# Hybrid GLA/attention layer on 8 cores: first TensorE passes in another order, gate and state products in fewer passes, queries evicted ahead of the scan

### What does this kernel compute?

```python
x = x + 0.5 * swiglu(rmsnorm(x), w_ffn1_in, w_ffn1_out)          # d_ff 2816
gq, gk, gv, gr, glr, sq, sk, sv, ga, gb = split(rmsnorm(x) @ w_in)
# branch A: gated linear attention, 4 heads, dk 128, dv 256, gate rank 16
logit = glr @ w_gate_up + b_gate                                  # (T,16) @ (16,512)
la = log_sigmoid(logit) / 16
b = cumsum(la)                                                    # the scan
o = A @ v + (q * exp(b)) @ S                                      # A: causal, decayed q k
S_new = exp(b_last) * S + (k * exp(b_last - b)).T @ v
o_gla = rmsnorm(o, gla_norm) * silu(gr)
# branch B: 16 heads over a window of 128 keys and the own chunk, with sinks
m = sigmoid(ga) * (o_gla @ w_branch_gla) + sigmoid(gb) * (o_swa @ w_branch_swa)
x = x + m @ w_out
x = x + 0.5 * swiglu(rmsnorm(x), w_ffn2_in, w_ffn2_out)
y = rmsnorm(x, norm_final)
# outputs: y, S_new and the newest 128 keys and values, of the prompt and of the sample
```

### What was edited?

- `first_blocks`: the passes with the low weights are placed between those of the high ones, instead of all at the end; one warm-up product fewer. The low part of unit 0, which a negative list index had put on GpSimd, is made by VectorE, as that of unit 1 already was.
- The gate block (`GLR`) holds, in 96 columns, three copies of the 16 high and 16 low gate columns side by side, so two passes replace three; its eviction writes high and low parts, and the logit product (`LG`) against a stacked, split `gup` is one float32r pass. `gup` comes with the weight unit, not by a DMA of its own.
- The state of the prompt and of the sample, of which a core needs only one, share one tile: one product instead of two with the state, one instead of two for its growth, with masks from the table.
- `SQ` units move ahead of the scan steps (`LA`), and the own keys `kg` are read from PSUM instead of being copied from `gk`.

Parts of the diff that only place tiles, declare semaphores or rearrange the host's arrays are left out.

```diff
--- before.py
+++ after.py
...
@@ -92,8 +93,8 @@
 
     u("GLR0", ("RS", 0), "SK0", "SV0", ("XI", 0))
     u("GK0", ("XI", 1), ("VK", 0), ("LG", 0), "SQ0.0", ("SP", 0), "SQ0.1", "SQ0.2")
-    u("GK1", ("LA", 0), ("LG", 1), "SQ0.3", ("DE", 0), ("SP", 1), "SQ1.0", "SQ1.1", ("QT", 0), ("KD", 0))
-    u("GK2", ("LA", 1), ("LG", 2), "SQ1.2", ("DE", 1), ("SP", 2), ("PT", 0), "SQ1.3", "GQ0.0", ("QT", 1), ("KD", 1))
+    u("GK1", "SQ0.3", ("LA", 0), ("LG", 1), ("DE", 0), ("SP", 1), "SQ1.0", ("QT", 0), "SQ1.1", ("KD", 0))
+    u("GK2", "SQ1.2", "SQ1.3", ("LA", 1), ("LG", 2), ("DE", 1), ("SP", 2), ("PT", 0), "GQ0.0", ("QT", 1), ("KD", 1))
     u("GK3", ("LA", 2), ("LG", 3), "GQ0.1", ("DE", 2), ("SP", 3), ("PT", 1), ("SC", 0), "GQ0.2", ("SC", 1), ("EX", 0),
       "GQ0.3", ("KD", 2))
     u("GV0", ("PR", 0), ("GT", 0), "GR0.0", ("EX", 1), ("AV", 0), ("LA", 3), ("PT", 2), ("SC", 2), "GR0.1", ("DE", 3),
...
@@ -231,7 +232,7 @@
 RAW, RAW_GROWN = 4, (4, 3, 2, 2)
 WPARTS, WPARTS_LATE = 4, 2
 AHEAD, AHEAD_LATE, AHEAD_DVE = 3, 5, 3
-FIRST, WARM = 5, 8
+FIRST, WARM = 5, 7
 
 
 def slots(grow, none=()):
@@ -264,7 +265,7 @@
 
 def low_on_pool(u):
 
-    return 2 <= u < U_LATE or (u < U_F2I and "." not in MIX_UNITS[u - U_MIX])
+    return 2 <= u < U_LATE or (U_LATE <= u < U_F2I and "." not in MIX_UNITS[u - U_MIX])
 
 
 LOW_RANK = [sum(low_on_pool(v) == low_on_pool(u) and v not in NATIVE for v in range(u + 1)) for u in range(N_UNITS)]
...
@@ -523,7 +524,22 @@
 
             if 2 * KF <= u < U_MIX:
                 return FO_SPLIT[(u - 2 * KF) % len(FO_SPLIT)][1] * P
+            if u == U_MIX:
+                return KD * GRANK + GH * GDK
             return UC
+
+        def gate_columns(w, u):
+
+            return w[:, 0:KD * 3 * 2 * GRANK].rearrange("p (k c i r) -> p k c i r", k=KD, c=3, i=2)
+
+        def gate_raw(u):
+
+            r = raw[RAW_SLOT[u][0]][:, 0:KD * GRANK].rearrange("p (k r) -> p k r", k=KD)
+            return r.unsqueeze(2).broadcast_to([P, KD, 3, GRANK])
+
+        def gate_up_raw(u):
+
+            return raw[RAW_SLOT[u][0]][0:3 * 2 * GRANK, KD * GRANK:KD * GRANK + GH * GDK]
 
         def halves(x, f, late):
 
...
@@ -578,13 +594,21 @@
             for q in range(NB):
                 sp.wait_ge(s_y, q + 1)
                 sp.dma_start(o_y[:, q * BC:(q + 1) * BC], xt[:, q * BC:(q + 1) * BC]).then_inc(s_out, 16)
-            sp.wait_ge(s_out, 16 * (8 + NB))
+            sp.wait_ge(s_out, 16 * (7 + NB))
 
         @block.gpsimd
         def _(pool):
 
             for u in range(N_UNITS):
-                if low_on_pool(u) and u not in NATIVE:
+                if u == U_MIX:
+                    gate = gate_columns(parts(u)[0], u)
+                    pool.wait_ge(s_wH, SPLIT_RANK[u])
+                    pool.tensor_tensor(gate[:, :, :, 1], gate_raw(u), gate[:, :, :, 0].bitcast(F32), ALU.subtract
+                                       ).then_inc(s_gate_low, 1)
+                    pool.wait_ge(s_gate_low, 1)
+                    pool.tensor_tensor(gup[:, :], gate_up_raw(u), gup[:, :].bitcast(F32), ALU.subtract
+                                       ).then_inc(s_low_pool, 1)
+                elif low_on_pool(u) and u not in NATIVE:
                     n = unit_cols(u)
                     high, low = parts(u)
...
@@ -676,10 +700,18 @@
                 for i in range(WARM):
                     mm(norm_bank[:, :], fs[:, 0:P], fs[:, :])
 
-                def lows_of_x(k):
+                def low_of_x(k):
                     pe.wait_ge(s_h, k + 1)
                     for u in range(2):
-                        mm(banks[u][:, :], parts(u)[0][:, k * P:(k + 1) * P], hL[:, k], start=False, stop=False)
+                        m = mm(banks[u][:, :], parts(u)[0][:, k * P:(k + 1) * P], hL[:, k], start=False,
+                               stop=(k == KD - 1))
+                        if k == KD - 1:
+                            m.then_inc(s_unit, 1)
+
+                def low_of_w(u, k):
+                    if k == 0:
+                        pe.wait_ge(*parted(u))
+                    mm(banks[u][:, :], parts(u)[1][:, k * P:(k + 1) * P], hH[:, k], start=False, stop=False)
 
                 for k in range(KD):
                     pe.wait_ge(s_high, k + 1)
@@ -687,17 +719,17 @@
                         if k == 0:
                             pe.wait_ge(s_wH, SPLIT_RANK[u])
                         mm(banks[u][:, :], parts(u)[0][:, k * P:(k + 1) * P], hH[:, k], start=(k == 0), stop=False)
+                    if k >= 1:
+                        low_of_w(0, k - 1)
                     if k >= 2:
-                        lows_of_x(k - 2)
+                        low_of_w(1, k - 2)
+                    if k >= 3:
+                        low_of_x(k - 3)
+                low_of_w(0, KD - 1)
                 for k in (KD - 2, KD - 1):
-                    lows_of_x(k)
-
-                for u in range(2):
-                    pe.wait_ge(*parted(u))
-                    for k in range(KD):
-                        m = mm(banks[u][:, :], parts(u)[1][:, k * P:(k + 1) * P], hH[:, k], start=False,
-                               stop=(k == KD - 1))
-                    m.then_inc(s_unit, 1)
+                    low_of_w(1, k)
+                for k in range(KD - 3, KD):
+                    low_of_x(k)
 
             for kind, name, units, b in STEPS:
                 if kind == "F1I":
@@ -712,11 +744,20 @@
                     full_block(b, units, hidH, hidL, FO_SPLIT, (s_hid, 0))
                 elif kind == "NM":
                     pass
+                elif kind == "GLR":
+
+                    out = bank_free(b)
+                    u, rows = units[0], 3 * 2 * GRANK
+                    pe.wait_ge(*parted(u))
+                    for k in range(KD):
+                        pe.wait_ge(s_h, KD + k + 1)
+                        gate = parts(u)[0][:, k * rows:(k + 1) * rows]
+                        mm(out[0:rows, :], gate, hH[:, k], start=(k == 0), stop=False)
+                        m = mm(out[0:rows, :], gate, hL[:, k], start=False, stop=(k == KD - 1))
+                    m.then_inc(s_unit, 1)
+                    norm(1)
                 elif kind in FULL:
-
-                    full_block(b, units, hH, hL, ready=(s_h, KD) if kind == "GLR" else None)
-                    if kind == "GLR":
-                        norm(1)
+                    full_block(b, units, hH, hL)
                 elif kind in WINDOWED:
                     window_block(b, units[0])
                 elif kind in PARTED:
@@ -774,8 +815,7 @@
                 elif kind == "LG":
 
                     pe.wait_ge(*emptied("GLR", 0))
-                    pe.wait_ge(s_mixin, 16 * 4)
-                    mm(bank_free(b)[:, :], gup[:, name * P:(name + 1) * P], glr[0:GRANK, :]).then_inc(s_att, 1)
+                    mm(bank_free(b)[:, :], gup[:, name * P:(name + 1) * P], glr[:, :]).then_inc(s_att, 1)
                 elif kind == "PT":
 
                     pe.wait_ge(s_kd, name + 1)
@@ -868,15 +908,12 @@
                     pe.wait_ge(*emptied("KT", 0))
                     pe.wait_ge(*emptied("VT", 2 * name + 1, 2))
                     pe.wait_ge(*emptied("PS", name))
-                    pe.wait_ge(s_state, 16)
                     v = gvo[0:NO, name * GDV:(name + 1) * GDV]
                     out = bank_free(b)
                     mm(out[0:NO, 0:GDV], A[0:NO, name, :], v, stop=False)
-                    mm(out[0:NO, 0:GDV], qebo[:, name], state_o[:, name], start=False, stop=False)
-                    mm(out[0:NO, 0:GDV], qebs[:, name], state_s[:, name], start=False)
+                    mm(out[0:NO, 0:GDV], qeq[:, name], state[:, name], start=False)
                     out = bank_free(b + 1)
-                    mm(out[:, 0:GDV], kdTo[0:NO, name], v)
-                    mm(out[:, GDV:2 * GDV], kdTs[0:NO, name], v).then_inc(s_att, 1)
+                    mm(out[:, 0:GDV], kdTo[0:NO, name], v).then_inc(s_att, 1)
 
         @block.scalar
         def _(act):
@@ -902,6 +939,12 @@
                 elif s >= WPARTS:
 
                     act.wait_ge(s_unit, U_LAST_FULL + 1)
+                if u == U_MIX:
+                    act.activation(gate_columns(wH[s], u)[:, :, :, 0], gate_raw(u), ACT.Copy)
+                    rows = slice(2 * 2 * GRANK, 3 * 2 * GRANK)
+                    act.wait_ge(s_gate_zero, 1)
+                    act.activation(gup[rows, :], gate_up_raw(u)[rows], ACT.Copy).then_inc(s_wH, 1)
+                    return
                 act.activation(wH[s][:, 0:n], raw[RAW_SLOT[u][0]][:, 0:n], ACT.Copy).then_inc(s_wH, 1)
 
             def square(n, k):
@@ -975,9 +1018,8 @@
                     all_rstd(1)
 
                     act.wait_ge(s_unit, U_MIX)
-                    act.dma_start(gup[:, :], gate_up).then_inc(s_mixin, 16)
                     act.dma_start(cvc[:, :], cache_v).then_inc(s_mixin, 16)
-                    act.dma_start(state_s[:, :, :], state_in).then_inc(s_state, 16)
```

(99 more changed lines are left out.)

8 lines of the change are left out of this document (3 added, 5 removed).

### What does the profiler show before the change?

How to read it: one execution, slowest core, us unless ns; L and a number is a source line. 1 busy time by engine, 2 the same in 40 slices (tenths; PEclk the granted TensorE clock), 3 DMA queues, 4 the chain that set the end, 5 groups by cost and what they waited for, 6 DMA issues and landing times.

```text
span 729.8 us, 7959 instructions; the slowest of 8 cores (724.5 to 729.8 us)
## 1 busy us (share of the span) xinstructions
PE 705.6 (97%) x2993; PEld 514.7 (71%) x2993; DVE 410.8 (56%) x621; ACT 246.6 (34%) x312; POOL 240.6 (33%) x103
## 2 busy tenths in 40 slices
PE   7899999999999999999999998999999999999995
PEld 4688888888888888888888655777766645566663
DVE  4596645546546441121116476787952587798795
ACT  5442222222222213121222234343221334755574
POOL 1356444444544444434443443444332000000000
PEclk9999999999999999999999999999999999999999
DMA  8423332223223223332333345553767399999992
GB/s 273 138 86 116 98 104 88 90 92 108 86 88 112 80 80 104 85 104 79 109 97 120 131 144 161 157 144 87 231 184 222 93 313 326 343 318 341 319 339 97
DMA packets 33078, 114.69 MB, mean 157 GB/s; under 512 B 4352, under 2 KB 4960, under 8 KB 33040
## 3 DMA queue, kind: packets, MB, share of 16 engines
q1 hardware_dynamic: 30752, 110.00, 48.1%
q10 hardware_dynamic: 2288, 4.18, 2.0%
HBM read 112.56 MB, written 1.70 MB: 157 GB/s over the span
## 4 chain that ended last, share of the span: by engine, by line
PE 73%; DMA 13%; DVE 9%; ACT 2%; issue 2%; ACTq 0%; POOL 0%; SPq 0%; DVEq 0%
PE bank L597 71%; DMA raw<-f 10%; DMA raw<-mix 2%; DVE hL L1122 1%; DVE wL L1068 1%; DMA raw<-f1i 1%; DVE A L1407 1%; ACT wH L905 1%; DVE kg L1112 0%; PE bank L825 0%; PE bank L663 0%; DVE osHL L1059 0%; DVE gb L1295 0%; DVE kst_s L1059 0%; POOL wL L591 0%
## 5 line engine op out<-in xcount | busy, mean ns | idle before, releaser
L591 POOL TENSOR_TENSOR wL<-raw,wH 128x1024 fp32r<-128x1024 f32 (+1 forms) x99 | 240.4, 2432 | 313.6 <-ACT wH L905 313.5
L905 ACT ACTIVATE wH<-raw 128x1024 fp32r<-128x1024 f32 (+1 forms) x168 | 174.5, 1045 | 241.0 <-PE bank L597 127.3
L597 PE MATMUL bank<-hH,wH 128*128 128x512 f32 (+1 forms) x472 | 186.3, 398 | 0.3 <-POOL wL L591 0.3
L597 PE MATMUL bank<-hL,wH 128*128 128x512 f32 (+1 forms) x472 | 183.4, 391 | 2.7 <-DVE hL L1122 2.7
L597 PE MATMUL bank<-hH,wL 128*128 128x512 f32 (+1 forms) x472 | 182.0, 391 | 0.0
L597 PEld LDWEIGHTS bank<-hL,wH 128*128 128x128 f32 x472 | 88.4, 188 | 25.0 <-DVE hL L1122 3.5
L597 PEld LDWEIGHTS bank<-hH,wH 128*128 128x128 f32 x472 | 88.6, 188 | 23.3 <-issue 2.5
L597 PEld LDWEIGHTS bank<-hH,wL 128*128 128x128 f32 x472 | 88.5, 188 | 21.0
L1068 DVE TENSOR_TENSOR wL<-raw,wH 128x1024 fp32r<-128x1024 f32 x69 | 82.6, 1223 | 16.5 <-ACT wH L905 15.4
L597 PE MATMUL bank<-wH,hO 128*96 128x512 f32 x204 | 70.6, 427 | 1.1 <-DVE wL L1068 0.5
L597 PE MATMUL bank<-hidH,wH 128*128 128x512 f32 x176 | 69.5, 395 | 0.0
(11 more groups left out here) (241 smaller groups left out, 691.3 us busy)
## 6 DMA issues: line engine op xcount, KB each, us to landing
raw<-mix SPq DMA_DIRECT2D x75, 512.0 KB, 6.1
raw<-f SPq DMA_DIRECT2D x66, 512.0 KB, 17.7
raw<-f1i SPq DMA_DIRECT2D x44, 512.0 KB, 3.4
raw<-f1o SPq DMA_DIRECT2D x16, 448.0 KB, 3.3
raw<-f1o SPq DMA_DIRECT2D x8, 512.0 KB, 3.5
xT<-x ACTq DMA_DIRECT2D x2, 512.0 KB, 7.3
xT<-x SPq DMA_DIRECT2D x2, 512.0 KB, 11.7
tab<-table ACTq DMA_DIRECT2D x1, 626.5 KB, 7.5
```

Of the source, the lines that this page charges most:

```text
L591: pool.tensor_tensor(low[:, 0:n], raw[RAW_SLOT[u][0]][:, 0:n], high[:, 0:n].bitcast(F32), ALU.subtract).then_inc(s_low_pool, 1)
L597: return pe.matmul(out, lhsT, rhs, start=start, stop=stop, skip_group_check=True)
L905: act.activation(wH[s][:, 0:n], raw[RAW_SLOT[u][0]][:, 0:n], ACT.Copy).then_inc(s_wH, 1)
```

### How long did it take before?

| | before |
|---|---|
| time, median of 3 runs | 733.98 us (733.65 to 734.39) |
| the profiled execution | 731.63 us; span of its slowest core 729.8 us |
| spans of the 8 cores | 724.5 to 729.8 us, granted clock 0.995 to 0.999 |
| PE busy | 705.6 us (97%) |
| DVE / ACT / POOL busy | 410.8 / 246.6 / 240.6 us |
| PE / DVE busy in 380 to 430 us | 48.90 / 27.29 us |
| PE / DVE busy in 430 to 480 us | 47.38 / 36.79 us |
| PE / DVE busy in 500 to 550 us | 48.90 / 33.11 us |
| DMA share in 50 to 280, 500 to 550, 600 to 729 us | 0.31, 0.67, 0.91 |

### What was expected?

TensorE was taken to bound the start, mixing stage and state products; 3.5 + 1.9 + 2.6 + 2.5 + 2.5 - 4 = 9 us won gave 725.0 us, range 721.0 to 730.5.

### Faster or slower?

About level: a run takes 0.36% less time than it did.

The changed kernel takes 730.96 us (median of 10 runs, 729.14 to 732.42) against 733.88 us of the kernel before (10 runs on the same chip): a ratio of 0.9964, 95% interval 0.9948 to 0.9980. That is 2.9 us faster, where 9 us were forecast and the range ended at 730.5 us. The profiled execution took 729.14 us, with spans of 721.2 to 727.3 us on the eight cores. In the session of the first four experiments every timed execution had one die at a lower clock (in the traces 0.81 from about 590 us on, on some cores also for 4 to 15 us earlier), so of those four only the traces up to 590 us are used, and no time is given.

A forecast was written before the change was run, and what follows sets the result against it.

The forecast's parts named there:

- all three places: The start, the mixing stage and the state products: TensorE is what the others wait for in each.
- The prediction's last step: From about 585 us: weight loads lead, but TensorE's progress releases the first, so the end moves with it.
- The start: First two blocks: low passes placed between the others, shorter first `hL`, one warm-up product fewer; 3.5 us won.
- The gate block: Mixing stage: 8 of 24 passes go, at 0.24 us each; 1.9 us won.
- Logit products in one pass: Mixing stage: four products go from two-part float32 to one pass each; 2.6 us won.
- queries ahead of the scan: Mixing stage: query transposes waited 3.4 us for `junk`, now evicted ahead of the scan; perhaps 2.5 us won.
- 4 us for waits on VectorE: Mixing stage: taken off for the VectorE, ScalarE and GpSimd chain, some 2 us more gate eviction, and other VectorE waits.
- The state products: Two of five 256-column float32 products a head go, 8 x 0.45 = 3.6 us, of which 2.5 us is counted.
- the 358 us behind the start: After the start: a solid run of TensorE, so nothing absorbs the 3.5 us won there.
- The way to the other side: Mixing stage: longer gate eviction and extra operations meet GpSimd's low parts, VectorE sets the pace; 736 us; slower 0.04.

The follow-up runs named there:

- the first four experiments: Changed kernel with 10 warm-up products; with 8 idle passes before the second norm product; with the former unit order; with all three waits filled. No times given.

### Why was the prediction wrong: the gain was 2.9 us instead of 9?

The prediction treated TensorE as the engine that everybody waits for in all three places, and took whatever left its list as time won. The direction was right; the size was too large by a factor of three. Main cause: the change took work away just where something else was about to end last, so TensorE came to stand idle, for 1.8 to 2.7 us at a time in the middle part and for 1 to 2 us once or twice at the start, and many of these waits were followed by a stretch at 1.2 instead of 2.4 GHz. The granted clock of the profiled execution fell from 0.998 to 0.991 (median of the cores); the half-clock time rose from 0.9 to 9.8 us a core, which at half pace is up to 4.5 us of lost work. Filling three of the waits with passes that nobody needs, at otherwise equal code and addresses, took the time from 730.7 to 727.4 us (ratios to the kernel before of 0.9958, 0.9936 to 0.9980, and 0.9895, 0.9868 to 0.9922) and the clock back to 0.995 to 0.998. The prediction's last step held: it had the end of the kernel, where weight loads lead, move with TensorE, and the first `mB` write and the end both came 2.9 us earlier.

- **The start, put down as 3.5 us: 0.9 us arrived.** The new pass order did what was said: the last `hL` piece was there 1.9 to 5.7 us earlier, by core, and nothing piled up behind it. The first `hL` fell from 2.35 to 0.75 us, as forecast. The step that failed was the warm-up. One product fewer was counted as 0.9 us of TensorE work saved (the row behind it, 7.70 us, holds 15 of 16 records; all eight products took 8.7 us); but the warm-up now starts at 1.45 us, ends at 9.6 to 10.8 us, and the first operand arrives at 11.1 to 12.5 us. After that wait all eight cores ran at half clock for 3.41 us or more. With 10 warm-up products instead of 7 there was no half-clock stretch at the start, and the first norm product came 2.5 us instead of 0.9 us earlier than before. The last 1 us of the 3.5 stayed away even so.
- **The gate block, eight passes fewer, 1.9 us: nothing arrived.** Its product is followed by the norm's, which needs a sum of squares from VectorE. TensorE waited 1.8 us for it, and on four cores fell to half clock. Eight passes put back there left the norm product where it was (392.5 us against 392.7) and the kernel no later at 474 and 590 us. The profile before shows no wait there, since the eight passes filled it.
- **Logit products in one pass and queries ahead of the scan, 2.6 and 2.5 us, less 4 us for waits on VectorE.** The queries were evicted 2.4 and 4.2 us earlier than before; at 474 us the kernel stood 0.2 us behind the old one. From the end of the feed-forward part to there, gate block included, the net was 0.4 us, where the prediction had 3 (7 less 4). The 4 us held too little. The gate's eviction grew by 2.3 us on VectorE (copy 1.65 us, subtraction 0.69 us), about the 2 us forecast; but between 453 and 461 us seven cores waited 2.0 to 2.7 us for the attention's `pts` or for the query copy `junk`, four of them still for `junk`, and all seven ran at half clock behind it. With the former order of units the kernel was just as fast at 590 us.
- **The state products, put down as 2.5 of 3.6 us: 3.1 us arrived,** the one term that was too small. From the first product of the state step to the first `mB` write the median over the cores fell from 67.2 to 63.6 us, which is all of the 3.6 us, and was 67.0 us again with the eight products that the change had saved put back; that kernel took 733.8 us, a ratio of 0.9986 (0.9972 to 1.0001) to the kernel before. On the four cores where TensorE had no wait in this step it took 62.6 us; the other four waited 1.7 to 1.9 us for VectorE (`vtmp`) and took 64.6 to 66.4 us, so here too a part was given back.
- **Not in the sum at all: 1.45 us of slower passes.** In a stretch of 344 us with the same instructions, full clock and no wait, the changed kernel took 345.45 us. The removed state tile, the new `gup` and the longer table had moved `xT`, `hH`, `hL` and the hidden tiles by 1664 bytes. With a spare tile of that size the stretch took 344.00 us again on all cores, while a kernel without it took 345.44 to 345.46 us on the same chip. The prediction took the 358 us behind the start for a solid run in which nothing is absorbed; that held, but something was added. The spare tile alone gave 730.7 us, within the noise of the changed kernel's 731.0: the time that it wins up to 387 us was lost again in the waits and the half-clock stretches up to 474 us.
- **The way to the other side, 736 us by VectorE beside GpSimd,** didn't come about, but its mechanism is in the trace: the last addition of squares took 2.74 us beside a GpSimd low part, where the one before it took 0.68 us. It isn't new: in the kernel before the same addition took 2.78 us. The Trainium skill, page "SBUF — State Buffer", section "SBUF: two separate sides", describes the port pair that VectorE and GpSimd share as "an exclusive lock, not a bandwidth split". By that rule, the trace agrees: the operation ended about when GpSimd's did, at 392.6 and 392.1 us.

With the three waits filled and the former addresses the kernel took 7.2 us less than the kernel before: 3.3 us came with the filled waits, about 3 us lie at the state products, and some 0.9 us are left for all the rest. The 1.8 us missing to 9 us are about the size of the gate block's term, work taken from a place where TensorE only came to wait; no run takes them apart.

The clock as rows show it, in windows of core 0 of the changed kernel (busy us and count of PE, PEld, DVE, ACT and POOL, then PEclk, the granted clock as a share of 2.4 GHz, the DMA share and GB/s):

```profile
10.00:20.00 10.00, 7.83 (x24) 5.32 (x23) 7.75 (x10) 9.17 (x13) 1.51 (x1) 0.83 0.99 328
...
394.00:404.00 10.00, 10.00 (x66) 9.35 (x65) 8.28 (x14) 3.33 (x4) 4.80 (x2) 0.87 0.50 159
...
450.00:460.00 10.00, 7.31 (x37) 5.31 (x35) 9.65 (x16) 5.73 (x14) 7.44 (x3) 1.00 0.46 157
460.00:470.00 10.00, 10.00 (x38) 6.38 (x38) 7.63 (x24) 1.75 (x6) 0.03 (x1) 0.83 0.15 47
```

The fall comes after the idle time, when PE is fully busy again: at 460 to 470 us it shows 10.00 us busy and 38 matmuls at a clock of 0.83. Busy time hides the loss. The Trainium skill, page "TensorE: Matmul & The Clock Gate", section "What's actually happening", says that "the default state is throttled, and activity releases the throttle". The trace agrees in that idle time comes first and half clock behind it. It isn't certain in the single case: of eight cores with the same 1.8 us wait for the sum of squares, four fell. And in the kernel before all eight cores waited 1.7 to 2.6 us for `junk` at 435 to 441 us, and one fell. So the length of the wait alone doesn't decide, and what does is open.

With the start part of the change alone, in the kernel before, the 0.9 us won were still there at 438 us, gone at 474 us and 0.3 us at 590 us. Its trace has half-clock stretches that began at 436 to 440 us on five of eight cores, against one core in the kernel before, behind waits for `junk` that both kernels have (1.8 to 3.7 us against 1.7 to 2.6 us). That fits the same cause, but no run filled that wait. Nor was it tried which of the moved tiles sets the pace of the passes.

### What carries over to other kernels?

Where an engine has a solid row of work, ask what would end last if the work you take away were gone: a wait that the work fills exactly doesn't show in the profile before. When TensorE is left with waits of 2 us, compare the granted clock of both kernels first, and try cheap passes into a free bank in the gap: here 6.3 us of useless work made the kernel 3.3 us faster. After any change of the memory layout, count the matmuls of a stretch that nobody touched, and move the tiles back before explaining the rest.

### What did the runs show of the hardware that was not expected?

- The spacing of float32r passes of 128x512 with a fresh 128x128 load each depends on where their operands lie in SBUF: 233.3 ns in the mean at one placement, 234.3 ns with the tiles 1664 bytes lower, on every core and on two sets of runs at each placement, at full clock.
- A TensorE wait of 1.8 us was followed by a half-clock stretch on four of eight cores, and the waits of 1 to 2 us at the start by one on all eight; in the kernel before waits of 1.7 to 2.6 us on all eight cores were followed by one on a single core. The stretches between the start and the last few us lasted 3.41, 6.83 or 10.24 us.
- TensorE can be given more work and end earlier: 10 instead of 7 warm-up products and 16 idle passes took the mean granted clock from about 0.990 to 0.996 and 3.3 us off the time, at equal addresses.
